# Casting part of layer one's FFN weights twice, with the store at the second cast

## What was changed

Ten up tiles (5, 7, ... 23) and six down halves (5, 7, ... 15) of layer one are cast in the second slot without a store. In the third slot they are cast again from float32, and stored then; later uses load them as before. The casts of layer two begin at place 121 instead of 80 and end where they did. Some places of the first three slots move by a fraction to a few places, of which two tables are shown in part.

```diff
+def is_stored(v):
+
+    n = {"up": lambda: v[4], "down0": lambda: 2 * v[4], "down": lambda: 2 * v[4] + 1}.get(v[0])
+    return n is None or v[1:4] != (0, 0, 0) or n() not in AGAIN["up" if v[0] == "up" else "down"]
...
         for c in range(N_EARLY[0] if l else 0, NPAIR):
             cast(("up", 0, l, 0, c - 2) if c >= NUP else ("ahead", l, c), "up", ("up", 0, l, 0, c), 0, 2048)
+            if l == 0 and c in AGAIN["up"]:
+                cast(("up", 1, l, 0, c - 2), "up", ("up", 1, l, 0, c), 0, 2048)
...
             cast(at, "down", (("down0", "down")[half], 0, l, 0, m), 0, NPAIR // 2 * 128)
+            if l == 0 and n in AGAIN["down"]:
+                cast((at[0], 1) + at[2:], "down", (("down0", "down")[half], 1, l, 0, m), 0, NPAIR // 2 * 128)
...
-AHEAD_AT = [39.2, 39.3, 42, 58, 58.5, 61, 63.5]
+AHEAD_AT = [39.2, 39.3, 41, 58, 58.5, 61, 62.5]
...
-    "gelu": [(0.9, (0,)), (2.4, (1,)), (2.9, (2,)), (3.9, (3,)), (5.15, (4,)), (8.4, (5,)), (9.4, (6,)), (9.9, (7,)), (10.4,
-             (8,)), (10.4, (9,)), (11.4, (10,)), (11.9, (11,)), (12.9, (12,)), (15.15, (13,)), (15.9, (14,)), (16.8, (15,)),
+    "gelu": [(0.9, (0,)), (2.4, (1,)), (2.9, (2,)), (3.9, (3,)), (5.15, (4,)), (8.4, (5,)), (9.4, (6,)), (11.4, (7,)), (11.9,
+             (8,)), (11.9, (9,)), (12.4, (10,)), (12.4, (11,)), (12.9, (12,)), (15.15, (13,)), (15.9, (14,)), (16.8, (15,)),
...
+AGAIN = {
+    "up": [5, 7, 9, 11, 13, 15, 17, 19, 21, 23],
+    "down": [5, 7, 9, 11, 13, 15],
+}
...
-EARLY_AT = [80, 319.8]
+EARLY_AT = [121, 319.8]
...
             if (u, i) in wc_no:
-                n_store[n % size] += 1
-                cast[n % size] = src_cast[(ring, n)] = wc_no[(u, i)]
+                src_cast[(ring, n)] = wc_no[(u, i)]
+                if is_stored(u):
+                    n_store[n % size] += 1
+                    cast[n % size] = wc_no[(u, i)]
             else:
...
-                elif at + part == cols:
+                elif at + part == cols and is_stored(wc_list[k][2]):
                     sp.wait_ge(w_cast, k + 1)
                     sp.dma_start(out=rows_of(wb[name], first, cols), in_=whole_of(wc_list[k])).then_inc(out_sem, 16)
...
         for k, u in enumerate(wc_list):
             ring, n, _, out_sem, name, first = tile_of(u)[:6]
-            stored_at.setdefault((name, first), []).append((k, out_sem, stores_of[(ring, n)]))
+            if ring == "early" or is_stored(u[2]):
+                stored_at.setdefault((name, first), []).append((k, out_sem, stores_of[(ring, n)]))
```

More of the change, by code:

```diff
@@ L196 @@
     "rin": [-1.05, -1.0, -0.95, -0.85, 2.9, 5.0, 6.0, 7.6, 11, 12.55, 14.5],
-    "rgate": [-0.8, -0.3, -0.2, 0.1, 8.15, 8.75, 9.1, 12.85, 15.55, 15.7, 17.85],
+    "rgate": [-0.8, -0.3, -0.2, 0.1, 8.15, 8.75, 9.6, 13.35, 15.2, 15.55, 17.35],
     "rblk": [0.5, 1.6, 3.6, 9.7, 10.7, 11.6, 18.2, 18.7],
     "rexp": [4, 12.1, 20],
-    "rsqrt": [5.5, 6.5, 13.6, 14.2, 21.1, 22.1],
+    "rsqrt": [4.5, 6.5, 13.6, 14.2, 21.1, 22.1],
     "rscan": [7, 7.1, 8.2, 9.2, 14.2, 15.2, 16, 18.1, 24.6, 25.0, 26.2],
@@ L207 @@
     "rin": [-1.05, -1.0, -0.95, -0.85, 2.45, 2.9, 6.0, 7.1, 12.05, 13, 15],
-    "rgate": [-0.8, -0.3, -0.2, 1.1, 9.1, 9.15, 9.75, 12.85, 15.55, 16.7, 18.85],
+    "rgate": [-0.8, -0.3, -0.2, 1.1, 9.1, 9.15, 9.75, 12.85, 16.55, 16.7, 18.85],
     "rblk": [0.5, 1.6, 3.6, 9.7, 10.7, 11.6, 18.2, 18.7],
-    "rexp": [4, 12.0, 19.9],
-    "rsqrt": [5.6, 6.6, 13.6, 14.2, 21.1, 21.1],
-    "rscan": [7, 7.1, 8.2, 9.2, 14.2, 15.2, 16, 18.1, 24.5, 24.9, 26.1],
+    "rexp": [4, 13.0, 20.9],
+    "rsqrt": [5.6, 6.6, 13.6, 14.7, 21.6, 21.6],
+    "rscan": [7, 7.1, 8.2, 10.2, 14.2, 15.2, 16, 18.1, 24.5, 26.1, 26.15],
     "rout": [27.6, 28.1, 31, 31.05, 33.1, 33.5, 34.5, 37],
@@ L276 @@
     "xload": 7,
-    "lsq": [14.05, 14.5, 15.2, 15.7, 17.05, 17.1, 19.45, 19.65],
+    "lsq": [14.05, 14.5, 14.7, 15.7, 17.05, 17.1, 19.45, 19.65],
     "lnorm": 20.3,
```

## The program it belongs to

```python
def conv_ffn(hn, w_up, conv_w, conv_b, w_down):
    up = causal_depthwise_conv(hn @ w_up, conv_w, conv_b)
    gate, val = jnp.split(up, 2, axis=-1)
    return (jax.nn.gelu(gate) * val) @ w_down
...
    for layer in range(DEPTH):
        if layer < N_A_LAYERS:
            h = h + recurrent_block(rms_norm(h, a_norm[i]), ...)
        else:
            h = h + swa_layer(rms_norm(h, b_norm[j]), k_sh, v_sh, ...)
        h = h + conv_ffn(rms_norm(h, f_norm[layer]), f_w_up[layer], f_conv_w[layer],
                         f_conv_b[layer], f_w_down[layer])
```

## Where the time went without the edit

| | |
|---|---|
| median of three runs | 3179.1 us (3176.84 to 3703.25) |
| the profiled execution | 3184.54 us, span of its slowest core 3183.0 us |
| TensorE matmuls busy | 3015.0 us, 95% of the span |
| VectorE, ScalarE, GpSimd busy | 65%, 62%, 47% |
| DMA moved | 620.98 MB, mean 195 GB/s |
| memory read, written | 530.98 MB, 86.25 MB |
| median issue to landing, staged up and down loads | 6.6 us, 5.5 us |

### One profiled run, no edit

The page is one execution under the profiler, slowest core; times in us unless marked ns, Lnnn a source line. Parts: engine busy times, 40 slices in busy tenths (PEclk is TensorE's granted clock), DMA queues, the critical chain, the costliest instruction groups (busy, mean ns, idle before and its releaser), DMA issues.

```text
span 3183.0 us, 57077 instructions; the slowest of 8 cores (3163.6 to 3183.0 us)
## 1 busy us (share of the span) xinstructions
PE 3015.0 (95%) x14584; PEld 1336.3 (42%) x14584; DVE 2057.9 (65%) x3012; ACT 1957.6 (62%) x3965; POOL 1485.9 (47%) x1764
## 2 busy tenths in 40 slices
PE   5688899999999999999999999999999999999999
PEld 1233344444444444444444444444444444444444
DVE  5575377586684876848758483847658484847464
ACT  4566268284682865828648475766767585766642
POOL 5857648266373563744715243332525253442432
PEclk8798999999999999999999999999999999999999
DMA  7698976776767667666664544445454544444434
GB/s 248 200 281 270 307 243 204 235 236 204 244 221 236 229 204 236 210 220 222 197 216 143 172 152 150 167 148 168 152 169 146 186 142 152 163 153 140 154 129 154
DMA packets 224363, 620.98 MB, mean 195 GB/s; under 512 B 26032, under 2 KB 39216, under 8 KB 224048
## 3 DMA queue, kind: packets, MB, share of 16 engines
q1 hardware_dynamic: 205616, 550.21, 53.8%
q10 hardware_dynamic: 18432, 67.12, 6.0%
HBM read 530.98 MB, written 86.25 MB: 194 GB/s over the span
## 4 chain that ended last, share of the span: by engine, by line
PE 72%; ACT 7%; issue 7%; DVE 5%; DMA 4%; POOL 4%; SPq 0%; ACTq 0%; DVEq 0%; POOLq 0%
PE psum L925 32%; PE psum L941 18%; PE psum L905 4%; PE psum L1021 3%; PE psum L951 3%; PE psum L853 3%; PE psum L861 2%; DMA stage<-w_up 2%; DVE agv L1356 2%; ACT L1030 2%; PE psum L881 1%; DVE acc L1305 1%; ACT agv L1173 1%; PE psum L1004 1%; DMA stage<-w_down 1%
## 5 line engine op out<-in xcount | busy, mean ns | idle before, releaser
L925 PE MATMUL psum<-fxn,wup 128*128 128x512 bf16 x6144 | 1387.5, 383 | 37.7 <-POOL wup L1448 18.7
L1356 DVE SCALAR_TENSOR_TENSOR agv<-psum,ffnc,agv 128x511 f32<-128x511 f32 (+1 forms) x1536 | 1052.4, 740 | 282.2 <-ACT tails_f L1177 280.4
L925 PEld LDWEIGHTS psum<-fxn,wup 128*128 128x128 bf16 x6144 | 602.9, 99 | 790.9 <-issue 116.6
L1173 ACT ACTIVATE agv<-psum,ffnc 128x512 f32<-128x512 f32 x768 | 585.5, 780 | 211.1 <-PE psum L925 163.1
L941 PE MATMUL psum<-actb,wd 128*128 128x512 bf16 x3072 | 687.8, 381 | 12.8 <-POOL actb L1524 6.6
L1524 POOL TENSOR_TENSOR actb<-agv 128x512 bf16<-128x512 f32 x384 | 503.4, 1320 | 287.1 <-ACT agv L1188 283.3
L1061 ACT ACTIVATE sq<-h 128x512 bf16<-128x512 f32 x256 | 157.4, 633 | 522.8 <-DVE h L1266 487.4
L1266 DVE TENSOR_TENSOR h<-psum,h 128x512 f32<-128x512 f32 x256 | 176.3, 689 | 452.2 <-PE psum L941 257.5
L941 PEld LDWEIGHTS psum<-actb,wd 128*128 128x128 bf16 x3072 | 296.0, 98 | 377.5 <-issue 38.9
L1510 POOL TENSOR_TENSOR agv<-agv,hal 128x4 f32<-128x4 f32 x288 | 61.9, 215 | 576.0 <-DVE agv L1356 576.0
L1188 ACT ACTIVATE agv<-agv 128x512 f32<-128x512 f32 x384 | 235.5, 633 | 91.0 <-DVE agv L1356 71.1
(11 more groups left out here) (99 smaller groups left out, 3144.7 us busy)
## 6 DMA issues: line engine op xcount, KB each, us to landing
wup<-w_up_b SPq DMA_DIRECT2D x360, 512.0 KB, 4.0
wd<-w_down_b SPq DMA_DIRECT2D x240, 384.0 KB, 3.8
stage<-w_up SPq DMA_DIRECT2D x96, 512.0 KB, 6.6
stage<-w_down SPq DMA_DIRECT2D x64, 384.0 KB, 5.5
lw<-w_in_b SPq DMA_DIRECT2D x77, 256.0 KB, 4.6
lw<-w_gate_b SPq DMA_DIRECT2D x77, 256.0 KB, 4.8
lw<-w_out_b SPq DMA_DIRECT2D x56, 352.0 KB, 5.6
h<-x ACTq DMA_DIRECT2D x32, 512.0 KB, 9.2
```

What stands on the lines that cost most here:

```text
L925: i = pe.matmul(bk, w[:, k, g, :], f_xn[:, k, :], start=k == 0, stop=k == KD - 1)
L1173: act.activation(out=acc[:, g, :], in_=ps[b], func=AF.Identity, bias=ffnc[:, l, ch, 3:4], scale=ffnc[:, l, ch, 2:3]).then_inc(facc_full)
L1356: dve.scalar_tensor_tensor(out=acc[:, g, 1 + tap:T], in0=ps[b][:, 0:T - 1 - tap], scalar=ffnc[:, l, ch, 1 - tap:2 - tap], in1=acc[:, g, 1 ...
```

## Forecast, written ahead of the run

The prediction took staged weights, not TensorE, to bound the kernel in the second slot. From 3179 us it took off 20 for stores left out and added 3 for late tiles: 3162 us, range 3141 to 3182.

## Measured

About level: a run takes 0.39% more time than it did.

The changed kernel took 3192.6 us (median) against 3179.1, a ratio of 1.0039 with a 95% interval of 1.0027 to 1.0052: slower by about 12 us, where 17 us less had been forecast. Runs that the chip disturbed on one of its two dies are left out of every comparison, and of the one profiled execution that was disturbed only the four cores of the other die are read.

A forecast was written before the change was run, and what follows sets the result against it.

The forecast's parts named there:

- 20 us gained in the second slot: Second slot: leaving out 7.6 MB of tile stores, about 26 us of DMA time, was taken to save 20 us.
- 3 us lost in the third: Third slot: 32 added cast pieces, about 31 us of GpSimd, mostly hidden; some tiles late, 3 us lost.
- nothing after it: Later slots: a fifth more layer-two casts per slot, at DMA shares of about 0.7, was to cost nothing.
- the second slot was held up by staged weights: Second slot: staged weights, not TensorE, bound the kernel; DMA engines busy 0.86 to 0.92 from 160 to 400 us.
- 26 us of DMA time: Second slot: the 7.6 MB of stores removed, a ninth of the traffic, at 288 GB/s; not all on the chain.
- 70 us more than a steady one: Second slot: about 171 to 425 us, some 70 us longer than the fifteen after it at 184 us each.
- The 18.7 us of waits for up casts: TensorE's existing waits for up casts, 18.7 us in all, given as grounds for some late tiles, 3 us lost.
- The strongest way to lose: Third slot: in-order GpSimd waits at re-casts for staged loads, delaying gating and squares 1 us at each of 32 pieces: 3191 us.

## Afterwards

### Why the prediction was wrong

Forecast were 3162 us, between 3141 and 3182, and 3192.6 were measured: 20 us gained in the second slot, 3 us lost in the third and nothing after it had been reckoned.

**What held.** That the second slot was held up by staged weights, and that leaving out 7.6 MB of stores there would shorten it, was right: with the stores put back into the second slot, and all else as changed, it took 250.9 us against 241.1, and with the moved places alone 248.1.

This gain does not hang on one execution: the second slot took 240.0 to 243.4 us in the five kernels that leave these stores out, and 248.1 to 250.9 in the five that store every tile at its first cast. The third and fourth slots repeat as well: 212.5 to 213.3 us and 211.9 to 212.6 in kernels whose edits leave the slot alone.

**The second slot's gain was mis-sized.** 20 us had been taken from 26 us of DMA time; the slot gave 8.5, or 9.8 against the kernel that differs in the stores alone. One premise was read too high: the slot was said to have 70 us more than a steady one, but that compared it with the mean of all fifteen later slots, 184 us. The next five took 201 to 202 us, so it had 48 more. The traffic fell (275, 256 and 271 GB/s in the three stretches, from 284, 270 and 309), and loads became faster: an up load into a staging buffer took 8.7 us in the median from issue to landing, over 48 on each of eight cores, against 9.1 before and 9.7 with the stores put back. But with four staging buffers a load starts only when a cast has freed one, and that wait hardly changed: SyncE's queue waited for up casts 103.9 us in that slot after and 104.6 before. Its own row, of the kernel after (core 1, 170 to 419 us; SPq is SyncE's queue):

```profile
SPq L1623 <- POOL wup L1464: 103.9, 38, 9.4
```

and of the kernel before (core 3, 171 to 421 us):

```profile
SPq L1606 <- POOL wup L1448: 104.6, 43, 10.0
```

So bytes taken off the DMA engines shortened one part of a round of load and cast by a tenth, and did not turn into time at the rate of their bandwidth. That this round is the limit is read from the traces and wasn't tried with more buffers. Whether the slot got shorter by the lighter traffic or by ring buffers that come free sooner was not separated either.

**The failed step: the third slot's price, put at 3 us because GpSimd and DMA seemed to have room.** It cost 11.1 us. Average room was not the question. GpSimd's work in the slot barely grew, from 113.7 to 116.6 us, since 17 pieces of layer two left it, and GpSimd was busy 55% of its length. But the pieces that left are not needed in that slot, while TensorE needs a second cast two up tiles after its place in the order, and GpSimd takes its instructions in order. The 18.7 us of waits for up casts that the 3 us leaned on said nothing of this slot: all of them stood in the second, and the third had none before. The order of time of the changed kernel shows what happened (core 2, GpSimd, then TensorE, then SyncE, then SyncE's waits for stored up tiles from 411 to 624 us):

```profile
463.02 0.19 POOL L1507 COPY state<-tu 128x1 f32<-128x1 f32 x1 [2.47 <-DVE tu L1354]
463.16 1.16 POOL L1508 TENSOR_TENSOR xo<-gg,tu 128x512 bf16<-128x512 bf16 x1
464.27 2.02 POOL L1464 CAST wup<-stage 128x1024 bf16<-128x1024 f32 x2
```

```profile
466.54 3.61 PE L941 MATMUL psum<-fxn,wup 128*128 128x512 bf16 x16 [1.70 <-POOL wup L1464]
```

```profile
454.25 0.61 SPq L1587 DMA_DIRECT2D w_up_b<-wup  x1
467.18 0.33 SPq L1652 DMA_DIRECT2D wup<-w_up_b  x1
```

```profile
SPq L1614 <- DMA w_up_b<-wup: 48.8, 9, 10.8
```

The two pieces had landed at 447.2 and 448.5 us and the buffer was free at 451.0, but GpSimd reached the cast at 464.3, after it had waited for VectorE. The third and fourth fences are the second way in which a second cast costs: it is stored from the ring buffer that the next loaded tile needs. TensorE was done with that buffer at 456.2 us, the store landed at 467.1, and SyncE's queue stood for these 10.8 us, with every later load behind it. TensorE waited for such loads 5.6 us in the slot, in the mean of the eight cores, and 6.2 us for the second casts of up tiles. The Trainium skill, PSUM — Partial Sum Buffer, section "Engine vs sequencer instructions", has the queues of ScalarE, VectorE and GpSimd strictly first in, first out; the trace agrees, with a cast whose data and buffer were ready 13.3 us before it began (464.3 - 451.0). The Trainium skill, DMA: Bandwidth & Descriptors, section "Anatomy of one DMA — SWDGE (gpsimd) path", says that a wait on a semaphore is done by the sequencer that issues, ahead of the transfer; the trace agrees, with the 10.8 us that SyncE's queue stood before it issued the load.

The runs show that these are three costs, of GpSimd's work, of the stores and of the order, and not one. With the store moved out of the third slot that slot took 212.3 us; with the second casts cut to 32 columns 209.5; with both 206.9; before the change 201.8. The last 5.1 us are left when the casts do next to nothing and store nothing. In that kernel TensorE waited 6.1 us for up casts whose data had all landed before GpSimd reached them, and 0.1 us for loaded up tiles, so it is the place of the casts in GpSimd's order that costs there; what the second float32 loads of the down tiles cost was not separated.

**A second failed step, a cost left out: the fourth slot.** Layer two's denser casts in the later slots had been priced at nothing, because DMA had room. The slot got 10.4 us longer: GpSimd was busy there 120.6 us instead of 109.5, came late with the gating products, and TensorE waited for them 6.4 us in the mean instead of 1.6. The casts' later start did this by itself (209.9 us without any second cast), and with the start put back the slot took 201.0. Two things make it up: the pieces with a gain, 1.9 us each, which now fall into a slot whose GpSimd also adds more halo sums, the terms that a convolution takes from the positions before (9 us of them against 3 in the third slot, core 4 before), with 207.2 us when the gain is left out; and the places at which the pieces fall, with 201.5 us when the plain ones start 0.6 of a place later. That last kernel moved a part of the loss on: its sixth slot took 205.0 us against 202.1 in the changed kernel and 200.8 before.

**The strongest way to lose had been named, and given too little.** It said that GpSimd, in order, would stand at second casts waiting for their staged loads and lose 1 us a piece, for 3191 us. The time came out there, 3192.6, but not by that way, so that the two agree is luck. All 160 staged up pieces of the eight cores had landed at least 2.6 us before GpSimd came to them. GpSimd did stand at the second casts of the down tiles, 17.4 us in the mean of the cores, but for earlier stores from their ring buffers, and TensorE waited only 1.5 us for these tiles. The up casts were late because of the work and the waits ahead of them, and half of the loss stood a slot later.

**The main cause,** then: the sixteen stores left out gave 8.5 us in the second slot, and making room for and doing the second casts cost 21.5 us in the third and fourth (11.1 + 10.4), because both put casts into GpSimd's order just where TensorE depends on it, and in the third slot also because SyncE's queue stood behind the stores. The three slots make 13.0 us, all fifteen from the second on 12.4, against a median 13.5 us longer.

### What to carry to other kernels

When work moves to an in-order engine that is half idle, look at the instruction just ahead of its new place and at what that one waits for, not at the engine's busy share; here TensorE stood 4.5 us for two cast pieces that took 0.37 us and had their data 16 us before they began. If the engine's product is written to a ring buffer that is stored from, add the landing of the store to the time until the buffer's next load. And price the work that is pushed aside to make room: in this case it lengthened the fourth slot by 10.4 us, where the added work lengthened the third by 11.1. The fourth slot got all of that back when the pieces were made plain and begun 0.6 of a place later, but the sixth then took 2.9 us more than in the changed kernel, so a shift has to be judged over all the slots that it touches.

### What the hardware showed that had not been expected

A wait of TensorE can cost more than its own length. In the kernel with short, unstored second casts, the 16 matmuls right after the wait of 4.51 us took 6.18 us, where 16 take 3.62 us elsewhere in the slot. After the wait of 1.70 us in the changed kernel 16 took 3.61 us, so a short one did not cost this. The granted clock in the stretches around the wait of 4.51 us, core 2 (stretch, its length, busy us of the engines, clock, DMA share, GB/s):

```profile
500.00:516.00 16.00, 15.89 (x74) 7.28 (x75) 13.44 (x18) 15.94 (x32) 9.90 (x12) 1.00 0.70 240
516.00:522.00 6.00, 1.49 (x6) 0.48 (x6) 6.00 (x8) 4.20 (x11) 4.78 (x8) 0.82 0.20 65
522.00:528.00 6.00, 6.00 (x19) 2.21 (x17) 3.44 (x6) 1.12 (x3) 4.13 (x6) 0.61 0.53 175
528.00:540.00 12.00, 10.81 (x52) 4.19 (x50) 9.53 (x13) 10.59 (x23) 6.51 (x8) 1.00 0.44 132
```

After 4.5 us idle the clock stands at 0.61 on average for 6 us, so for much of them at the lower of its two levels, 1.2 GHz. The same shows in sum: in the fourth slot TensorE's idle time grew by 7.1 us (6.1 to 13.2) and its busy time, for the same matmuls, by 3.3 us (195.54 to 198.88), at a mean granted clock of 0.979 instead of 0.990. So a third of what that slot lost was longer matmuls.
